# One weight load held back behind a gather, and idle TensorE time filled with spare matmuls, around the routing of a mixture-of-experts encoder layer

**Profiler page.** One profiled execution on the slowest core, in us unless ns is written; L12 is line 12 of the kernel. 1 busy time (PEld: TensorE's weight loads), 2 busy tenths in 40 slices (PEclk: granted clock), 3 DMA queues, 4 the chain that ended last, 5 costly groups with the idle time before them and its releaser, 6 DMA issues.

```text
span 794.2 us, 13274 instructions
## 1 busy us (share of the span) xinstructions
PE 733.1 (92%) x5221; PEld 636.0 (80%) x5221; DVE 556.6 (70%) x1027; ACT 391.9 (49%) x651; POOL 40.0 (5%) x39
## 2 busy tenths in 40 slices
PE   6999999999999899999999999999648999998974
PEld 6989999999999899977788989987536777776631
DVE  4144967788884999767753466574786889988657
ACT  4347762457425432245556532310325888878512
POOL 0000000000000000000000000000010000000056
PEclk8999999999999999999999999999758999999987
DMA  8332121131232324144020692660665999999673
GB/s 240 110 114 72 58 85 56 53 103 36 84 97 96 111 103 127 40 158 166 16 70 31 219 371 94 153 233 26 253 227 183 365 375 357 385 370 383 229 260 135
DMA packets 95407, 131.96 MB, mean 166 GB/s; under 512 B 10672, under 2 KB 77232, under 8 KB 95344
## 3 DMA queue, kind: packets, MB, share of 16 engines
q1 hardware_dynamic: 87632, 106.98, 40.2%
q0 software_dynamic: 3360, 12.06, 4.7%
q10 hardware_dynamic: 4352, 12.06, 3.9%
HBM read 111.13 MB, written 19.81 MB: 165 GB/s over the span
## 4 chain that ended last, share of the span: by engine, by line
PE 71%; DVE 12%; ACT 6%; DMA 5%; issue 4%; SPq 1%; POOL 0%; ACTq 0%; DVEq 0%; POOLq 0%
PE pp L827 27%; PE pw L1169 12%; PE pp L1025 5%; PE pp L1192 5%; PE pp L807 3%; PE pw L885 2%; ACT w_hi L1259 2%; DVE w_lo L1711 2%; PE pw L994 2%; PE pp L1155 2%; PE pw L974 2%; PE pp L958 1%; PE pw L1060 1%; DMA xtok<-in_x_prompt_dram 1%; PE pp L783 1%
## 5 line engine op out<-in xcount | busy, mean ns | idle before, releaser
L827 PE MATMUL pp<-x_hi,w_hi 128*128 128x288 f32 (+1 forms) x608 | 188.0, 309 | 4.6 <-DVE w_lo L1711 3.2
L827 PE MATMUL pp<-x_lo,w_hi 128*128 128x288 f32 (+1 forms) x608 | 179.6, 295 | 0.0
L827 PE MATMUL pp<-x_hi,w_lo 128*128 128x288 f32 (+1 forms) x608 | 179.5, 295 | 0.0
L827 PEld LDWEIGHTS pp<-x_hi,w_hi 128*128 128x128 f32 (+1 forms) x608 | 114.9, 189 | 12.8 <-issue 9.8
L827 PEld LDWEIGHTS pp<-x_lo,w_hi 128*128 128x128 f32 (+1 forms) x608 | 113.9, 187 | 0.2
L827 PEld LDWEIGHTS pp<-x_hi,w_lo 128*128 128x128 f32 (+1 forms) x608 | 113.8, 187 | 0.0
L1711 DVE TENSOR_TENSOR w_lo<-w_raw,w_hi 128x2048 fp32r<-128x2048 f32 (+1 forms) x30 | 67.1, 2235 | 33.0 <-ACT w_hi L1259 32.8
L2154 DVE TENSOR_TENSOR glo<-wgu,ghi 128x1024 fp32r<-128x1024 f32 x64 | 76.7, 1218 | 5.8 <-ACT ghi L1535 5.8
L1535 ACT ACTIVATE ghi<-wgu 128x1024 fp32r<-128x1024 f32 x64 | 65.6, 1054 | 5.9 <-DMA wgu<-in_w_up_dram 5.9
L1169 PE MATMUL pw<-ghi,xTh 128*112 128x512 f32 x128 | 53.2, 416 | 7.6 <-issue 7.6
L1259 ACT ACTIVATE w_hi<-w_raw 128x2048 fp32r<-128x2048 f32 (+1 forms) x30 | 55.9, 1865 | 4.9 <-ACT gring L1295 4.1
(11 more groups left out here) (339 smaller groups left out, 1594.7 us busy)
## 6 DMA issues: line engine op xcount, KB each, us to landing
w_raw<-in_w_in_dram SPq DMA_DIRECT2D x23, 1024.0 KB, 5.3
wgu<-in_w_gate_dram SPq DMA_DIRECT2D x16, 1024.0 KB, 13.0
wgu<-in_w_up_dram SPq DMA_DIRECT2D x16, 1024.0 KB, 15.2
wd<-in_w_down_dram SPq DMA_DIRECT2D x16, 1024.0 KB, 14.6
ys_d<-ysb ACTq DMA_DIRECT2D x16, 448.0 KB, 6.4
gates_d<-gring ACTq DMA_DIRECT2D x16, 288.0 KB, 2.1
w_raw<-in_w_out_dram SPq DMA_DIRECT2D x4, 1024.0 KB, 6.4
gates_early<-gates_d SPq DMA_DIRECT2D x4, 576.0 KB, 4.0
```

Of the source, the lines that this page charges most:

```text
L827: mm = pe.matmul(pp[0:wide, b, 0:HT], lw, rx, start=(k == 0 and y == 0), stop=(k == last and y == 2))
```

**Timings so far.**

| what | value |
|---|---|
| time, median of 3 (lowest to highest) | 797.79 us (796.51 to 798.28) |
| the profiled execution: its time, its span | 796.04 us, 794.2 us |
| PE busy | 733.1 us (92%) |
| DVE busy | 556.6 us (70%) |
| ACT busy | 391.9 us (49%) |
| mean granted TensorE clock | 0.962 |
| share of PE in the chain that ended last | 71% |

**Reference program.**

```python
g_sel = jnp.argmax(g_logits, -1)
e_logits = jnp.take_along_axis(e_logits, g_sel[:, None, None], axis=1)[:, 0]
e_prob = jax.nn.softmax(e_logits, -1)
top_p, top_i = lax.top_k(e_prob, TOP_K_WITHIN)       # 2 of 4
...
for g in range(N_GROUPS):
    h = jax.nn.silu(jnp.einsum('nd,edf->nef', xt, w_gate[g])) * jnp.einsum('nd,edf->nef', xt, w_up[g])
    y = y + jnp.einsum('nef,efd->nd', h * combine[:, g, :, None].astype(h.dtype), w_down[g]).astype(F32)
```

**Patch.** SyncE waits for the first gather's landing (m_g[0]) before it requests the fourth expert's weights. A helper `spin(n)` issues n matmuls of the 128x128 identity by itself in float32, into a PSUM bank that nothing reads at that point; it is called in four places between the router of the last tile and the first expert's matmuls.

```diff
@@ SyncE @@
             expert_down(2)
             sp.wait_ge(s_x1d, 16 * NT)
             sp.wait_ge(s_tx, 2 * NT)
+            sp.wait_ge(m_g[0], 16)
             expert_gate_up(3)
             expert_down(3)
@@ TensorE @@
+            def spin(n):
+
+
+                for _ in range(n):
+                    pe.matmul(pp[:, 2, 0:P], ident[:], ident[:], start=True, stop=True)
+
...
             router(3)
             ranks(0)
             turn_x1(4)
+            spin(4)
             router(4)
+            spin(12)
             ranks(1)
             slot_tokens(0)
             slot_tokens(1)
+            spin(12)
...
             expert_tokens(0)
+            spin(6)
             for e in range(NX):
                 expert_gate_up(e)
```

**Predicted.** A serial chain from the last router to expert 0, with TensorE waiting at half clock, was taken as the bound. Gather 0.3, transposes 0.9 and expert 0's matmuls 2.2 sum to 3.4 us: 794.4 us, range 791.8 to 797.2.

**Outcome.**

| | before | after |
|---|---|---|
| median time | 796.79 us (20 runs, 794.05 to 800.04) | 794.7 us (20 runs, 790.73 to 799.46) |
| the profiled execution's span | 794.2 us | 790.8 us |
| mean granted TensorE clock | 0.962 | 0.976 |
| PE busy | 733.1 us, 5221 instructions | 737.5 us, 5289 instructions |

The account below looks back on a forecast made before the run.

Parts of the forecast that it names:

- The main term: Expert 0's 24 matmuls: clock back about when the gather lands, 5.78 us in place of 7.97, 2.2 us saved.
- two small ones: Ahead of expert 0's matmuls: 0.3 us from the first gather, 0.9 us from the eight transposes.
- an effect that I had counted at nothing: Last tile's router, 3.61 us at half clock: left as it is, four spins probably too late.
- The first gather and the transposes: Before expert 0: gather 4.53 us towards 4.2, 0.3 us; eight transposes 1.77 to about 0.9 us, 0.9 us.
- The last router: Router of the last tile, 3.61 us at half clock: four spins probably too late, no saving counted.
- the other case: At the last router: if the four spins do hold the clock, 1.8 us more are saved.
- The held-back load: Fourth expert's 3 MB, moved to where queues are idle: frees little, 0.3 us on the first gather.
- The gap before expert 1: Between expert 0's and expert 1's matmuls: has no spins and keeps its cost.
- the savings reach the end whole: After expert 0: everything, later weight loads too, hangs on the routing chain, so its saving should reach the end whole.

Follow-up runs that it names:

- the third and fourth group: Only 12 spins behind the token lists and 6 behind expert 0's transposes, load as before: 795.26 us against 798.44 of before, ratio 0.9962.
- the third group alone: Only the 12 spins behind the token lists, no other spins, the fourth expert's load as before: one execution, 797.56 us.

**Why the prediction was right.**

The predicted time was 794.4 us and the measured one 794.7; the forecast of a faster kernel held, with a ratio of 0.9966 (0.9949 to 0.9982), which is 2.7 us against the 3.4 that I forecast. That the two times lie within 0.3 us of each other is in part luck: I started from a median of 797.79 us out of 3 runs, and the median of before over 20 runs is 796.79. The main term had the right size but an incomplete reason, two small ones were too large, and an effect that I had counted at nothing made up for them. That these errors cancel is luck as well.

**The main cause: the clock during expert 0's matmuls.** I had counted 2.2 us for the 24 gate and up matmuls of expert 0, from 7.97 to 5.78 us, if the twelve spins behind the token lists brought the clock back about when the gather lands. They did, at about 582.5 us with the landing at 585.2, and the matmuls took 5.80 us: 2.17 of the 3.20 us by which the stretch from the last router's start to expert 2's first gate and up matmul is shorter in after. With only the twelve spins behind the lists and the six behind expert 0's transposes kept, the matmuls took 5.80 us and the kernel ran at a ratio of 0.9962 (0.9937 to 0.9987), which the times cannot tell from the whole change. With the load held back and no spins they took 7.91 us. In the four traces with both of these groups they took 5.77 to 5.80 us, in the four without 7.91 to 8.55.

**What I had not seen: it takes both late groups.** I had credited the twelve spins alone. With these twelve and no others the clock came back as forecast, fell again at about 591.5 us in the wait for the split tokens, and the matmuls took 8.55 us, more than before. The six spins behind the transposes hold what the twelve have won. The Trainium skill, in TensorE: Matmul & The Clock Gate, under What's actually happening, says that "the default state is throttled, and activity releases the throttle", with 1.2 and 2.4 GHz as the two states. By that rule spins should help only if they leave no long rest before the work that counts; the traces agree: with a rest of 2.6 us before expert 0's matmuls they took 8.55 us, and with the six spins in that gap, which left 0.9 to 1.6 us of it, 5.77 to 5.80.

**The first gather and the transposes: 1.2 us counted, 0.24 us found.** I had counted 0.3 us for the gather and 0.9 us for the transposes. The transposes did go from 1.77 to 0.99 us and the gather from 4.53 to 4.38, but from the gather's issue to expert 0's matmuls it went only from 8.58 to 8.34 us. VectorE is what hides it. Its timeline in after (cols holds the routing weights, xTl and xTh are the low and the high part of the gathered tokens):

```profile
587.76 0.17 DVE L2160 TENSOR_TENSOR cols<-cols 128x5 f32<-128x5 f32 x1
587.96 1.09 DVE L2231 TENSOR_TENSOR xTl<-pp,xTh 128x896 fp32r<-128x896 f32 x1
```

The low part needs the high part, which ScalarE had ready at 587.17 us (started 586.25, 0.92 long). But the program puts the split behind the routing weights (cols), the last of which ended at 587.93 us. In before the two came almost together, the high part at 590.54 us and the weights at 590.36, so only some 0.2 us could be had from anything between the gather and the split. The mistake was to take the chain of waits as a list of savings: it names the input that came last, and not how close behind it the next one is.

**The last router: left as it was in my count, but it gave 0.84 us.** I had taken the four spins ahead of it to be too late to hold the clock, and priced the other case at 1.8 us. They did hold it, and with them alone in the kernel the router also took 1.96 us instead of 3.61. Of these 1.65 us only 0.84 came through to the gather's issue, and the same 0.81 to 0.85 us in every trace in which the router took 2.78 us or less. The logits of the last tile wait for VectorE's normalization of that tile as well. The step was wrong in its verdict, and the 1.8 us it named for the other case were double what reached the path. Nor are the 0.84 us the spins' work in every execution: of the four traces without these four spins, two (router 2.78 and 2.35 us) had the same gain, as the clock fell late by itself. What the group is worth on average is not shown; it lies between nothing and 0.84 us.

**The held-back load: small, as forecast.** It moved the fourth expert's 3 MB out of the stretch before the gather. The third gather now runs beside it and takes 9.5 us instead of 4.2, for which nothing waits. But it is not without use: with all spins and the load as before, the list is ready while weights still stream, the gather takes 5.33 us instead of 4.38, and 0.27 us of that reach expert 0. The stretch to expert 2 is nevertheless the same (44.51 against 44.54 us), since expert 1's matmuls ran 0.26 us shorter there. The times don't separate its share: 0.9974 (0.9948 to 1.0) for the spins alone, 0.9978 (0.9949 to 1.0007) for the load alone, 0.9966 for both. By the traces the load's own part is small: alone it made the stretch behind the gather's issue 0.22 us shorter, and on top of the spins it changed it by 0.02 us. That the load alone gives more has not been excluded by the times.

**The rest of the path.** The gap before expert 1 kept its cost, as forecast: 7.35 us for its matmuls against 7.30. That the savings reach the end whole is shown up to expert 14: weights stream without a break behind expert 1's gate and up matmuls, and SyncE issues the next of them when these matmuls end (610.86 us in before, 606.05 in after). From there to expert 14's first matmul it takes 120.90 us in before and 120.92 in a second trace of the changed kernel. In the first trace it took 122.07. The chain of waits near the end of that stretch:

```profile
715.37 1.77 issue
...
726.64 1.44 issue
728.08 5.77 PE pw L1179 x24
```

With a third wait of 0.80 us earlier this is 1.0 us more waiting than in before, 4.0 us against 3.0. The windows of 120 us behind the end of expert 1's matmuls show the reason (last three columns: granted clock, DMA share, GB/s), in before:

```profile
610.82:730.82 120.00, 117.92 (x575) 89.36 (x572) 104.44 (x111) 100.88 (x126) 11.75 (x12) 1.00 1.05 366
```

and in after:

```profile
606.01:726.01 120.00, 117.43 (x572) 89.05 (x570) 103.40 (x110) 99.71 (x124) 12.69 (x12) 1.00 1.05 363
```

The queues are as full (1.05), but move 363 GB/s instead of 366. That is 0.8%, or 1.0 us in 120. The second trace had 367 GB/s and waits of 3.0 us, so in this stretch the change gives nothing back. Behind expert 14 it is open: in the second trace the clock fell once more in a wait of 2.5 us near the end, the 16 matmuls that add up the experts' results took 9.77 us instead of 7.10, and the trace lost 2.9 us there against before; in the first trace it lost 0.24. Whether the change makes this more frequent no run shows. Sum of the stretch in the first trace (router, gather and transposes, expert 0, expert 1): 0.84 + 0.24 + 2.17 - 0.05 = 3.20 us, inside the 1.4 to 4.1 us that the times give. My 3.4 us came near by 0.96 us too much in one place and 0.84 too little in another.

**What to carry to other kernels.**

Spare matmuls in a wait pay when they bring the clock back before a long stretch of real matmuls and when nothing lets it fall again before that stretch; look at the granted clock just before the first real matmul, not at the end of the spins. Before a shorter wait is counted as a gain, look at each engine that feeds the next step and ask when its other input would have been ready: here an engine busy with unrelated small work hid 0.7 of the 0.9 us that the gather and the transposes had gained. Where single executions spread by 1% and the gain is a third of a per cent, compare the lengths of the stages that the change touches, each from a common start.

**What the runs showed of the hardware.**

- 16- to 32-column matmuls and eight transposes did not keep the clock up for long. In before they kept TensorE busy from 562.3 us, behind the output projection, to 565.7 us, and the clock stood at 0.50 throughout 566 to 567 us; it had fallen 0.2 us behind the last transpose. In the three other traces without the four spins it fell 1.1 to 2.5 us behind it, at the start or in the middle of the router. With four spins behind the same matmuls it stayed at 1.00 through the router in four traces of four, and with twelve more spins behind the router, in after, until after 572 us.
- Twelve spins at half clock brought the clock back 3.2 us after their start in the two traces of after, 3.8 us with the third and fourth group, 5.4 us with the four groups and the load as before and 5.6 us with the third group alone, where the gather landed 0.6 us later.
- When the clock falls or rises differs from run to run by a microsecond or more, with the same work before it. A router without spins took 3.61, 3.59, 2.78 and 2.35 us in four traces. Without the six spins expert 0's matmuls took 7.91 to 8.55 us. The gap before expert 1 cost 1.3 to 1.6 us in seven traces and nothing in the eighth. The Trainium skill, in the same page and section, calls the activity window behind the clock "free-running", not reset when the kernel starts; such differences are what that would give, though no run here shows the monitor itself.
- The late waits for weights can cost more than their own length: in two traces (four groups with the load as before, and the third and fourth group) the clock fell behind the last of them, and expert 14's matmuls took 7.32 and 7.36 us instead of 5.8. In the six other traces it did not.
- A part of the spread goes with the clock: of the 20 executions of the changed kernel the nine with a mean granted clock of 0.974 or more took 790.73 to 794.99 us, and the six with 0.971 or less took 795.38 to 799.46 us.
